# A decoder block on one core: h and hn kept in DRAM, scores in a buffer of their own, the front of a group beside the selection of the last one, a ring of 13 rows

## The chip, the core and the metric

The kernel runs on one core of a Trainium2 chip. The metric is the device time of the whole program in microseconds (us), from the first to the last instruction with what lies around them. Engines: PE (TensorE, matrix products and turns), DVE (VectorE), ACT (ScalarE), POOL (GpSimd) and SP (SyncE, which only asks for copies). Each engine works through its own list in order and waits on semaphores.

## What is computed

1024 tokens of width 1024 pass through one decoder block in float32. Two mixers read the same normalised input, attention over a window of 128 and retention in chunks of 128; their outputs are gated, merged and projected. Behind them stands a layer of 16384 single-neuron experts: each token has 8 heads, each head chooses 16 experts.

```python
h = h + hybrid_mixer(rms_norm(h, norm_mix), ...)          # x -> h
hn = rms_norm(h, norm_ffn)
q = (hn @ w_query)                                        # 8 heads x 2 halves x 128
s1, s2 = q[..., 0] @ sub_keys_1.T, q[..., 1] @ sub_keys_2.T
v1, i1 = top_k(s1, 16); v2, i2 = top_k(s2, 16)
top_score, pick = top_k(v1[..., :, None] + v2[..., None, :], 16)   # of 256 pairs
gate = softmax(top_score)
a = sum(hn * expert_u[index])                             # one row of 1024 per choice
out = sum(gate * gelu(a) * expert_v[index])
return rms_norm(h + out, norm_final)
```

## The kernel before

The tokens are cut into eight tiles of 128 (one token per partition) and four groups of two tiles (`GT = 2`). A group's work up to the choice of experts is its **front**, 102 stages in two lists: `EARLY` (67 stages: the norm, the projections A0 to GR, the two mixers, WO, the second norm, queries and keys of heads 0 and 1, the selection of head 0) and `LATE` (35 stages: queries and keys of heads 2 to 7, then `top`, `pick` and `index` of heads 1 to 7, then the indices turned). `top` and `pick` are rounds of maximum, its place and its removal on DVE; `index` makes expert numbers and gates of them.

Behind the front come the **gathers**, 2048 indirect copies of 128 rows of 4 KB (0.52 MB each), all asked for by POOL (L453) into a ring `rows` of `RING = 10` buffers. For each tile there are 128 of `peer_u`, one per choice: DVE multiplies the row with hn (held in PSUM as `hn_now`) and sums it (L1199). Then GELU and gate on ACT and DVE, and 128 of `peer_v`, one per token: PE multiplies the 128 rows with a column of coefficients and adds into `vsum` (L668). A **unit** is four such gathers. `sum` adds `vsum` to h, `scale` and `store` finish the tile.

The function `program()` writes one list, `PROGRAM`, out of which every engine takes its own instructions in order: u units, each followed by a v unit 35 units behind, and the front's stages spread between them. Below, **position n** is u unit n (0 to 255) with all that stands up to u unit n + 1: front stages first, then the v unit. Group 0's EARLY stands ahead of position 0 and its LATE at positions 0 to 21. For the other groups, with u0 = 64g, EARLY stands at u0 - 55 to u0 - 19 (group 1: 25 to 45) and LATE from u0 - 18 to u0 + 7. LATE's first 12 stages are queries and keys, so selections fill some 18 positions of its 26.

A gather's turn comes when the row ten gathers earlier has been used by DVE (u) or PE (v), so a late stage on either holds POOL. Work between PE and the others goes through four PSUM banks in the program's order. Weights come through two buffers of 2 MB (`wbuf`), asked for on SP, each as soon as the chunk two before it has been used by its last stage.

In SBUF, `xh` holds x and then h of five tiles (`XR = 5`) until the tile is stored; `retT_hn` holds two groups' hn. `scores` and `cands` (256 candidates a head) lie in `vg`, where the values v_r and the gates g_r of retention also lie: a group's `V` waits on ACT for the last `index` of the group before.

## Time and profile before

| | us |
|---|---|
| median of 3 runs (3824.52 to 3836.57) | 3836.39 |
| the profiled execution | 3832.57 |
| its span, first to last instruction | 3830.1 |
| busy: PE, DVE, POOL, ACT | 2209.0, 1984.7, 1959.0, 345.0 |

Busy times overlap, and none of them fills the span. The DMA engines moved 1258 MB. The profile gives what each engine did in any stretch of the span, with the granted clock of PE (1.0 is 2.4 GHz, 0.5 is 1.2 GHz), the mean busy share of the 16 DMA engines and the GB/s they moved. A matmul's end is modelled, so a busy PE is not PE at its peak.

### The profile page before, as it was taken

How to read it: one execution, taken by the hardware profiler on the slowest of the kernel's cores; microseconds unless marked ns; L12 is line 12 of the kernel's file. 1: busy time of each engine (PE TensorE's matmuls, PEld its weight loads, DVE VectorE, ACT ScalarE, POOL GpSimd, SP SyncE). 2: the span in 40 equal slices, each digit the busy share in tenths (PEclk: the TensorE clock that was granted, in tenths of full speed). 3: DMA queues.
4: the chain of work that ended last, by engine and by line, in shares of the span. 5: the costliest groups of instructions: out<-in, count | busy, mean ns of one | idle time of the engine just before them, and what ended most of it. 6: DMA issues, size and time to landing. Idle time of an engine off the chain costs nothing.

```text
span 3830.1 us, 27419 instructions
## 1 busy us (share of the span) xinstructions
PE 2209.0 (58%) x8762; PEld 970.6 (25%) x8762; DVE 1984.7 (52%) x4672; ACT 345.0 (9%) x751; POOL 1959.0 (51%) x2064
## 2 busy tenths in 40 slices
PE   7998005899642468796642468797642333333355
PEld 4546003444410133333310133333310000000011
DVE  2215896443579654534579644434579644444300
ACT  1201000211001011111001001111001000000000
POOL 0001433234566545545666545545666666666665
PEclk9999557999865688898765688898765555555576
DMA  4335666679999989999999989999998999999998
GB/s 153 110 132 189 242 205 254 224 271 339 387 375 332 353 336 376 350 373 389 391 377 335 356 334 378 342 371 391 383 382 329 365 386 381 386 381 385 377 380 343
DMA packets 384430, 1258.49 MB, mean 329 GB/s; under 512 B 34656, under 2 KB 39776, under 8 KB 384288
## 3 DMA queue, kind: packets, MB, share of 16 engines
q0 software_dynamic: 295376, 1075.19, 74.1%
q1 hardware_dynamic: 87760, 177.36, 12.6%
q10 hardware_dynamic: 1152, 4.19, 0.3%
q8 instruction: 71, 1.16, 0.1%
q14 instruction: 71, 0.58, 0.0%
HBM read 1252.42 MB, written 4.19 MB: 328 GB/s over the span
## 4 chain that ended last, share of the span: by engine, by line
PE 40%; DMA 23%; DVE 23%; POOL 7%; issue 7%; ACT 1%; DVEq 0%; POOLq 0%; ACTq 0%; SPq 0%
PE work L467 21%; DMA rows<-in_peer_v,indexT 19%; PE vsum L668 12%; DVE rows L1199 9%; POOL rows L453 7%; DMA rows<-in_peer_u,index_of 4%; PE work L632 3%; PE work L461 1%; DVE vg L874 1%; DVE sel L1161 1%; DVE vg L1157 1%; DVE vg L1149 1%; DVE top_i L872 1%; DVE top_i L878 1%; DVE pick_i L878 1%
## 5 line engine op out<-in xcount | busy, mean ns | idle before, releaser
L1199 DVE CUSTOM_DVE_ANT_0 rows<-rows,hn_now 128x1024 f32<-128x1024 f32 x1024 | 1221.0, 1220 | 835.9 <-DMA rows<-in_peer_u,index_of 805.8
L453 POOL DMA_INDIRECT rows<-in_peer_v,indexT x1024 | 976.5, 954 | 933.8 <-PE vsum L668 663.9
L453 POOL DMA_INDIRECT rows<-in_peer_u,index_of x1024 | 975.5, 953 | 921.5 <-DVEq L1176 370.0
L668 PE MATMUL vsum<-rows,zcoef 128*32 128x512 f32 x4096 | 766.3, 886 | 1144.1 <-DMA rows<-in_peer_v,indexT 1121.4
L467 PE MATMUL work<-wbuf,actT 128*128 128x512 f32 (+1 forms) x1792 | 799.6, 604 | 56.4 <-issue 36.3
L668 PEld LDWEIGHTS vsum<-rows,zcoef 128*32 128x32 f32 x4096 | 152.6, 140 | 1678.7 <-issue 1649.7
L467 PEld LDWEIGHTS work<-wbuf,actT 128*128 128x128 f32 x1792 | 350.7, 200 | 480.6 <-issue 466.1
L632 PE MATMUL work<-actT,wbuf 128*128 128x256 f32 x1024 | 233.7, 387 | 4.8 <-ACTq L803 3.0
L632 PEld LDWEIGHTS work<-actT,wbuf 128*128 128x128 f32 x1024 | 196.2, 194 | 56.4 <-issue 25.4
L461 PE MATMUL work<-const,index_f 128*128 128x128 f32 x8 | 2.8, 449 | 211.1 <-DVEq L1176 211.1
L467 PE MATMUL work<-wbuf,retT_hn 128*128 128x512 f32 x256 | 112.0, 594 | 0.0
L1086 DVE TENSOR_TENSOR qa<-work,qa 128x512 f32<-128x512 f32 x16 | 11.1, 692 | 143.7 <-PE work L467 143.7
L1199 DVE DVE_READ_ACCUMULATOR2_ANT dots<- 128x1 f32 x1024 | 84.9, 83 | 0.0
L467 PE MATMUL work<-wbuf,attT 128*128 128x512 f32 x128 | 67.4, 675 | 10.0 <-DVEq L1061 10.0
L461 PE MATMUL work<-const,retT_hn 128*128 128x128 f32 x128 | 26.0, 370 | 69.2 <-ACT retT_hn L725 58.8
L1218 DVE TENSOR_TENSOR xh<-xh,vsum 128x512 f32<-128x512 f32 x8 | 5.5, 688 | 116.1 <-PE vsum L668 115.7
L467 PEld LDWEIGHTS work<-wbuf,retT_hn 128*128 128x128 f32 x256 | 48.2, 190 | 63.0 <-issue 63.0
L1081 DVE TENSOR_TENSOR qk_m<-qk_m,qa 128x512 f32<-128x512 f32 x16 | 11.1, 693 | 99.0 <-ACTq L792 99.0
L815 ACT ACTIVATE expg<-expg 128x32 f32<-128x32 f32 x32 | 7.3, 229 | 606.5 <-DVEq L1131 606.3
L706 ACT ACTIVATE vg<-work 128x512 f32<-128x512 f32 x64 | 38.2, 596 | 259.2 <-PE work L467 172.4
L1213 DVE COPY zcoef<-dots 128x32 f32<-128x32 f32 x32 | 6.0, 189 | 101.5 <-issue 85.2
L976 DVE TENSOR_TENSOR spare<-work,rot 128x256 f32<-128x256 f32 x16 | 6.8, 425 | 99.3 <-PE work L467 99.3
(163 smaller groups left out, 1587.9 us busy)
## 6 DMA issues: line engine op xcount, KB each, us to landing
wbuf<-in_w_in SPq DMA_DIRECT2D x44, 2048.0 KB, 13.1
wbuf<-in_peer_w_query SPq DMA_DIRECT2D x16, 2048.0 KB, 19.2
wbuf<-in_w_ret_branch SPq DMA_DIRECT2D x8, 2048.0 KB, 8.8
wbuf<-in_w_out SPq DMA_DIRECT2D x8, 2048.0 KB, 16.5
rows<-in_peer_u,index_of POOLq DMA_INDIRECT x1024, 6.3
rows<-in_peer_v,indexT POOLq DMA_INDIRECT x1024, 6.3
wbuf<-in_w_att_branch SPq DMA_DIRECT2D x4, 2048.0 KB, 12.7
xh<-in_x SPq DMA_DIRECT2D x8, 512.0 KB, 13.2
```

The source lines that it names most:

```text
L453: pool.indirect_dma_start(rows[:, n % RING], None, table, bass.IndirectOffsetOnAxis(ap=places, axis=0),).then_inc(row_landed[n % RING], 16)
L461: return pe.transpose(dst, src, ident)
L467: last = pe.matmul(bank[:, 0:cw], lhs[:, k], weights[:, k, c0:c0 + cw], start=(k == 0), stop=(k == steps - 1))
L632: last = pe.matmul(bank[:, half * 256:(half + 1) * 256], w[:, k, c0:c0 + P], actT[:, k], start=(k == 0), stop=(k == KD - 1))
L668: last = pe.matmul(vsum[half][32 * j:32 * j + 32, :], zcoef[:, j, i % 16], rows[:, n % RING, half * CW:(half + 1) * CW], start=(i == 0), s ...
L872: ins = dve.max_index(place[:, 0:8], top[:, 0:8], values)
L874: ins = dve.match_replace(values, top[:, 0:8], values, LOWEST)
L878: ins = dve.max_index(place[:, 8:16], top[:, 8:16], values)
L1149: dve.tensor_tensor(hot_s, part[:, :, :, :].rearrange("p t w s -> p t (w s)").unsqueeze(3).to_broadcast([P, GT, 2 * TOPK, TOPK]), const[:, ...
L1157: ins = dve.tensor_tensor(hot_w, hot_w, top_if[:, tt].unsqueeze(2).to_broadcast([P, 2, TOPK, TOPK]), ALU.mult)
L1161: dve.tensor_reduce(sel[:, :, :, :].rearrange("p t w s -> p t (w s)"), hot_s, AX.X, ALU.add).then_inc(dve_step, 1)
L1199: dve.tensor_tensor_reduce(out=rows[:, n % RING], in0=rows[:, n % RING], in1=hn_now[:], scale=1.0, scalar=0.0, op0=ALU.mult, op1=ALU.add, ...
```

## The change

- `scores` and `cands` have a buffer of their own. `V` no longer waits for the last `index`; the keys of head 0 do.
- `xh` is no buffer any more but the place of g_r, and there is one group's `retT_hn`. x is loaded into hn's place for the norm and again into `xh` ahead of WO. At stage `hT`, ACT copies h and hn to DRAM (`h_dram`, `hn_dram`). `fetch` brings a tile's hn back (`hn_in`) ahead of its `load`, `hfetch` its h (`h_in`) ahead of `sum`.
- The ring has 13 rows.
- Group 1's EARLY begins at position 2 and ends at 27; EARLY of groups 2 and 3 stands at u0 - 84 to u0 - 37, LATE of groups 1 to 3 at u0 - 36 to u0 + 11. So EARLY of a group and LATE of the one before share positions: 0 to 21 for groups 0 and 1, 44 to 75 for 1 and 2, 108 to 139 for 2 and 3.
- The coefficients of v are placed in eight pieces a tile of four columns, before four of eight; `indexT` holds all tiles.
- All buffers of the front lie in one tensor, `arena`, and the buffer for the gathers' descriptors is 4096 bytes a partition instead of the default.
- The list `DENSE` is empty, so what the diff does for its tiles stands nowhere in the program. The gathers' order and arithmetic are unchanged.

```diff
-RING = 10
+RING = 13
 TILES = SEQ // P
 QN = 4
 NU = SLOTS // QN
 LAG = 3
-FIRST_1 = 25
-EARLY_FROM = 9
-LATE_AHEAD = 18
-LATE_INTO = 8
-XR = 5
+EARLY_AHEAD = 84
+LATE_AHEAD = 36
+LATE_INTO = 12
...
-    spread(LATE[:12], 0, 0, 1)
-    spread(LATE[12:], 0, 0, 22)
+            front.setdefault(at[("u", a // NU, a % NU)], []).extend(stages[cut[a - first]:cut[a - first + 1]])
+    spread([("front", 0, s) for s in LATE[:12]], 0, 1)
+    spread([("front", 0, s) for s in LATE[12:]], 0, 22)
     for g in range(1, GROUPS):
         u0 = 2 * g * NU
-        spread_units(EARLY, g, u0 - 2 * NU + (FIRST_1 if g == 1 else EARLY_FROM), u0 - LATE_AHEAD)
-        spread_units(LATE, g, u0 - LATE_AHEAD, u0 + LATE_INTO)
+        spread_units([("front", g, s) for s in EARLY], max(2, u0 - EARLY_AHEAD), u0 - LATE_AHEAD)
+        spread_units([("front", g, s) for s in LATE], u0 - LATE_AHEAD, u0 + LATE_INTO)
     out = [("front", 0, s) for s in EARLY] + [("load", 0, 0)]
+    before = {t: at[("v", t, 0)] - 2 for t in ROWED}
...
+            if i == 16 and tile + 1 < TILES:
+                out.append(("fetch", tile + 1, 0))
...
-            if i % 8 == 0 and i < 24:
-                out.append(("place", tile, i // 8 + 1))
+            if i % 4 == 0 and i < 28:
+                out.append(("place", tile, i // 4 + 1))
...
+            elif i == 20:
+                out.append(("hfetch", tile, 0))
...
-        xh = sb("xh", [P, XR, D])
...
-        indexT = sb("indexT", [P, 2 * GT, SLOTS], U32)
+        indexT = sb("indexT", [P, TILES, SLOTS], U32)
         gate_of = sb("gate_of", [P, 2 * GT, SLOTS])
         dots = sb("dots", [P, 2, SLOTS])
+        coefT = sb("coefT", [P, 2, P])
+        hn_in = sb("hn_in", [P, D])
+        h_in = sb("h_in", [P, D])
...
+                     scores=GT * 2 * PH * NKEY)
+        arena = sb("arena", [P, sum(SIZES.values())])
...
+        xh = g_r
+
         def retT(g):
-            return retT_hn[:, g % 2].rearrange("p (k t) -> p k t", k=KD)
+            return retT_hn.rearrange("p (k t) -> p k t", k=KD)
 
         def hn(tile):
-            return retT_hn[:, (tile // GT) % 2].rearrange("p (t d) -> p t d", t=GT)[:, tile % GT]
-        scores = vg[:, :, :, :].rearrange("p a b d -> p (a b d)").rearrange("p (t s k) -> p t s k", t=GT, s=2 * PH)
-        cands = vg[:, :, :, :].rearrange("p a b d -> p (a b d)").rearrange("p (t h c) -> p t h c", t=GT, h=PH)
+            return retT_hn.rearrange("p (t d) -> p t d", t=GT)[:, tile % GT]
+        scores = in_arena("scores").rearrange("p (t s k) -> p t s k", t=GT, s=2 * PH)
+        cands = in_arena("scores").rearrange("p (t h c) -> p t h c", t=GT, h=PH)
...
-                    if tile >= XR:
-                        sp.wait_ge(out_stored[tile % XR], 16 * (tile // XR))
                     if not is_first(g):
+                        sp.wait_ge(stored[t], 32 * g)
+                        sp.wait_ge(filled, fill_count(g - 1, ("hT", t, 0), 1))
                         sp.wait_ge(dve_made, dve_count(g - 1, ("KR", t, 0), "k"))
                     r0 = tile * P
-                    sp.dma_start(xh[:, tile % XR], x[bass.ds(r0, P), :]).then_inc(x_landed[t], 16)
+                    sp.dma_start(hn(tile), x[bass.ds(r0, P), :]).then_inc(x_landed[t], 16)
...
+                    if name == "WO0":
+                        for t in range(GT):
+                            sp.wait_ge(filled, fill_count(g, ("retT", t, 0), 1))
+                            sp.dma_start(xh[:, t], x[bass.ds((g * GT + t) * P, P), :]).then_inc(x_again[t], 16)
...
-                if i % 8 == 0:
-                    pe.wait_ge(coef_placed, 4 * tile + i // 8 + 1)
+                if i % 4 == 0:
+                    pe.wait_ge(coef_placed, 8 * rowed(tile) + i // 4 + 1)
...
-                    if tile >= 2 * GT:
-                        act.wait_ge(hn_loaded, tile - 2 * GT + 1)
-                    act.activation(hn(tile), xh[:, tile % XR], ACT.Square, accum_out=col(SS + t)).then_inc(act_step, 1)
+                    if g:
+                        act.wait_ge(filled, fill_count(g - 1, ("rmix", GT - 1, 0), 3))
+                    act.activation(v_r[:, t], hn(tile), ACT.Square, accum_out=col(SS + t)).then_inc(act_step, 1)
                     act.wait_ge(act_step, next_step())
                     act.activation(col(RMS + t), col(SS + t), ACT.Sqrt, bias=eps_t[:, 0:1],
                                    scale=1.0 / D).then_inc(act_made, 1)
                     act.wait_ge(dve_made, dve_count(g, stage, "rstd"))
-                    act.activation(hn(tile), xh[:, tile % XR], ACT.Copy, scale=col(RSTD + t)).then_inc(act_made, 1)
+                    act.activation(hn(tile), hn(tile), ACT.Copy, scale=col(RSTD + t)).then_inc(act_made, 1)
...
-                    if not is_first(g):
-                        act.wait_ge(dve_made, dve_count(g - 1, ("index", None, PH - 1), "index"))
...
+                        act.wait_ge(stored[t], 32 * g)
...
+                    tile = g * GT + t
+                    act.wait_ge(dve_made, dve_count(g, ("norm2", t, 0), "hn"))
+                    act.dma_start(h_dram[bass.ds(tile * P, P), :], xh[:, t]).then_inc(stored[t], 16)
+                    act.dma_start(hn_dram[bass.ds(tile * P, P), :], hn(tile)).then_inc(stored[t], 16)
...
+                    if n == 0 and g:
+                        act.wait_ge(dve_made, dve_count(g - 1, ("index", None, PH - 1), "index"))
...
-                    act.activation(hn_now[:], hn(a), ACT.Copy).then_inc(hn_loaded, 1)
+                        act.activation(hn_now[:], hn_in[:], ACT.Copy).then_inc(hn_loaded, 1)
+                    else:
+                        act.wait_ge(dve_made, dve_count(0, ("norm2", 0, 0), "hn"))
+                        act.activation(hn_now[:], hn(0), ACT.Copy).then_inc(hn_loaded, 1)
+                elif kind == "fetch":
+                    act.wait_ge(stored[a % GT], 32 * (a // GT + 1))
+                    act.wait_ge(hn_loaded, a)
+                    act.dma_start(hn_in[:], hn_dram[bass.ds(a * P, P), :]).then_inc(hn_fetched, 16)
+                elif kind == "hfetch":
+                    n = rowed(a)
+                    act.wait_ge(stored[a % GT], 32 * (a // GT + 1))
+                    if n:
+                        act.wait_ge(out_stored, 16 * n)
+                    act.dma_start(h_in[:], h_dram[bass.ds(a * P, P), :]).then_inc(h_fetched, 16)
...
+                        dve.wait_ge(x_again[t], 16 * (g + 1))
+                    hcol = xh[:, t, n * CW:(n + 1) * CW]
...
-                    if 4 * a + b >= 2:
-                        dve.wait_ge(used_pe, 8 * (4 * a + b - 1))
...
+                    if 8 * n + b >= 2:
+                        dve.wait_ge(used_pe, 4 * (8 * n + b - 1))
...
+                    dve.wait_ge(h_fetched, 16 * (rowed(a) + 1))
+                    h = h_in
...
-    nc = _bacc.Bacc("TRN2", target_bir_lowering=False, num_devices=1)
+    nc = _bacc.Bacc("TRN2", target_bir_lowering=False, num_devices=1, dynamic_dma_scratch_size=4096)
```

**How the order moves.** First DVE's list in group 0's selection, around the end of `index` of one head. Before (L1173 makes the gates, L1199 is u's product and the read of its sum, four times, L870 to L878 are the next `top`):

```order
L1171 RECIPROCAL small<-small 128x2
L1173 TENSOR_TENSOR gate_of<-expg,small 128x2x16
L1199 ISA rows,dots<-rows,hn_now 128x1024
L1199 ISA dots 128x1
...
L870 MAX top_v<-vg 128x8 x4
L872 MAX_INDEX top_i<-top_v,vg 128x8 x4
```

The same place of the change, head 2 at position 5 (L1249 gates, L1275 u's product; the names of the front's buffers have become `arena`):

```order
L1247 RECIPROCAL small<-small 128x2
L1249 TENSOR_TENSOR gate_of<-expg,small 128x2x16
L1052 TENSOR_TENSOR arena<-work,arena 128x8x32
L1053 TENSOR_TENSOR arena<-work,arena 128x8x32
L1054 TENSOR_TENSOR arena<-work,arena 128x512
L1056 TENSOR_TENSOR arena<-arena 128x512
L1067 SCALAR_TENSOR_TENSOR arena<-work,const 128x512 x4
L1073 TENSOR_REDUCE small<-arena 128x8
L1075 TENSOR_TENSOR small<-small,sinks 128x8
L1077 TENSOR_TENSOR small<-sinks,small 128x8
L1078 TENSOR_SCALAR small<-small 128x8
L1275 ISA rows,dots<-rows,hn_now 128x1024
```

Between the gates of group 0 and the next products there now stand the rotation of retention's queries and the masking of attention's scores of group 1. The same holds in the overlapped positions of groups 2 and 3, with a v unit on PE behind them.

Then ACT's list at the second norm of group 0's first tile. Before (L795 sum of squares, L797 root, L706 the drain of a turned block):

```order
L795 ACTIVATE retT_hn,small<-xh 128x1024
L797 ACT_TABLE_LOAD
L797 ACTIVATE small<-small,eps_t 128x1
L706 ACTIVATE actT<-work 128x4x128 x2
```

and now, with the two copies ahead of the drain:

```order
L847 ACTIVATE arena,small<-arena 128x1024
L849 ACT_TABLE_LOAD
L849 ACTIVATE small<-small,eps_t 128x1
L854 DMA h_dram<-arena 128x1024
L855 DMA hn_dram<-arena 128x1024
L759 ACTIVATE arena<-work 128x4x128 x2
```

Sixteen such copies go out from ACT; seven fetches of hn (L906) and eight of h (L912) stand further down in the same list, and eight more loads of x (L454) in SP's.

## Rows read from the trace of the kernel before

**Rows 1.** The page's slices: busy tenths of PE, DVE, DMA; GB/s.

```profile
PE   7998005899642468796642468797642333333355
...
DVE  2215896443579654534579644434579644444300
...
DMA  4335666679999989999999989999998999999998
GB/s 153 110 132 189 242 205 254 224 271 339 387 375 332 353 336 376 350 373 389 391 377 335 356 334 378 342 371 391 383 382 329 365 386 381 386 381 385 377 380 343
```

**Rows 2.** DMA: packets; GpSimd's queue (packets, MB, share of 16 engines).

```profile
DMA packets 384430, 1258.49 MB, mean 329 GB/s; under 512 B 34656, under 2 KB 39776, under 8 KB 384288
...
q0 software_dynamic: 295376, 1075.19, 74.1%
```

**Rows 3.** L1199 alone: stretch, length, DVE busy (count), clock, DMA share, GB/s.

```profile
372.70:577.90 205.20, 88.44 (x152) 0.55 0.65 225
...
597.30:980.50 383.20, 98.95 (x170) 0.93 0.75 278
```

**Rows 4.** The gathers alone (L453): the same columns, GpSimd's busy time.

```profile
0.00:349.50 349.50, 3.13 (x4) 0.97 0.36 128
349.50:372.70 23.20, 11.96 (x13) 1.00 1.00 382
372.70:577.90 205.20, 77.12 (x78) 0.55 0.65 225
577.90:597.30 19.40, 12.94 (x14) 0.50 0.82 294
597.30:980.50 383.20, 126.32 (x131) 0.93 0.75 278
...
3072.00:3744.00 672.00, 456.77 (x487) 0.60 1.00 382
```

**Rows 5.** The same stretches, all engines.

```profile
core 0: us, PE busy (x) PEld busy (x) DVE busy (x) ACT busy (x) POOL busy (x), PEclk, DMA share, GB/s
...
372.70:577.90 205.20, 15.21 (x76) 12.80 (x74) 183.35 (x543) 6.61 (x15) 77.12 (x78) 0.55 0.65 225
...
597.30:980.50 383.20, 331.94 (x1125) 168.63 (x1126) 176.47 (x364) 61.93 (x144) 126.32 (x131) 0.93 0.75 278
980.50:1303.20 322.70, 130.58 (x643) 54.65 (x645) 237.75 (x671) 20.27 (x36) 204.66 (x212) 0.65 0.97 363
1303.20:1843.10 539.90, 408.53 (x1545) 185.98 (x1538) 257.72 (x498) 67.92 (x153) 283.52 (x299) 0.87 0.96 364
1843.10:2165.10 322.00, 134.16 (x651) 56.57 (x653) 237.77 (x671) 20.27 (x36) 205.81 (x213) 0.66 0.97 365
2165.10:2707.30 542.20, 410.59 (x1538) 185.30 (x1531) 257.50 (x498) 67.92 (x153) 283.19 (x298) 0.85 0.95 361
2707.30:3055.40 348.10, 145.59 (x705) 60.20 (x707) 252.38 (x697) 17.55 (x32) 226.48 (x237) 0.66 0.96 364
3072.00:3744.00 672.00, 245.47 (x1142) 48.02 (x1146) 252.77 (x428) 11.40 (x21) 456.77 (x487) 0.60 1.00 382
```

**Rows 6.** Waits: PE from 372.7 to 620, GpSimd from 2165.1 to 2707.3.

```profile
PE work L461 <- DVEq L1176: 188.4, 1, 188.4
...
POOL rows L453 <- PE vsum L668: 178.3, 33, 17.2
```

**Rows 7.** The front of group 1, v's products alone (L668): PE, PEld.

```profile
597.30:980.50 383.20, 23.55 (x176) 4.96 (x176) 0.93 0.75 278
```

**Rows 8.** DMA issues: queue, count, KB each, us to landing.

```profile
out<-xh ACTq DMA_DIRECT2D x8, 512.0 KB, 4.1
```

**Rows 9.** Groups of instructions: placing the coefficients.

```profile
L1213 DVE COPY zcoef<-dots 128x32 f32<-128x32 f32 x32 | 6.0, 189 | 101.5 <-issue 85.2 <-PE vsum L668 14.6 <-DVE ka L959 0.6
```

**Rows 10.** GpSimd's gathers, from 384 to 577 and from 3072 to 3744.

```profile
L453 POOL DMA_INDIRECT rows<-in_peer_u,index_of x78 | 77.1, 989 | 132.1 <-DVE dots L1199 87.0 <-DVEq L1176 32.0 <-issue 13.1
...
L453 POOL DMA_INDIRECT rows<-in_peer_v,indexT x288 | 270.3, 939 | 154.6 <-PE vsum L668 87.5 <-issue 67.1
```

More of the change, by code:

```diff
@@ L1 @@
+import itertools
 from contextlib import ExitStack
@@ L77 @@
 LAG = 3
-FIRST_1 = 25
-EARLY_FROM = 9
-LATE_AHEAD = 18
-LATE_INTO = 8
-XR = 5
+EARLY_AHEAD = 84
+LATE_AHEAD = 36
+LATE_INTO = 12
+DENSE = ()
+ROWED = tuple(t for t in range(TILES) if t not in DENSE)
+ND = len(DENSE)
+BG = 8
+NBG = NKEY // BG
+SCAT = P // 4
+DENSE_FROM = 211
 def program():
-    units = []
     total = TILES * NU
-    for a in range(total + NU + LAG):
-        if a < total:
-            units.append(("u", a // NU, a % NU))
-        if a >= NU + LAG:
-            b = a - NU - LAG
-            units.append(("v", b // NU, b % NU))
+    timed = [(a, 0, ("u", a // NU, a % NU)) for a in range(total)]
+    first = [t for t in ROWED if t < 6]
+    count = len(first) * NU
+    for k in range(count):
+        if not DENSE:
+            tau = NU + LAG + k
+        elif k < count - 16:
+            tau = NU + LAG + (192 - NU - LAG) * k / (count - 16)
+        else:
+            tau = 192 + 2 * (k - count + 16)
+        timed.append((tau + 0.5, 1, ("v", first[k // NU], k % NU)))
+    for k in range(2 * NU):
+        timed.append((7 * NU + LAG + k + 0.5, 1, ("v", 6 + k // NU, k % NU)))
+    timed.sort()
+    units = [u for _, _, u in timed]
@@ L96, in program, with spread @@
     at = {u: p for p, u in enumerate(units)}
     front = {}
-    def spread(stages, g, first, end):
-        cut = [len(stages) * (p - first) // (end - first) for p in range(first, end + 1)]
-        for p in range(first, end):
-            front.setdefault(p, []).extend(("front", g, s) for s in stages[cut[p - first]:cut[p - first + 1]])
-    def spread_units(stages, g, first, end):
+    def spread(stages, p0, p1):
+        cut = [len(stages) * (p - p0) // (p1 - p0) for p in range(p0, p1 + 1)]
+        for p in range(p0, p1):
+            front.setdefault(p, []).extend(stages[cut[p - p0]:cut[p - p0 + 1]])
@@ L106, in spread_units @@
+    def spread_units(stages, first, end):
         cut = [len(stages) * (a - first) // (end - first) for a in range(first, end + 1)]
         for a in range(first, end):
-            front.setdefault(at[("u", a // NU, a % NU)], []).extend(
-                ("front", g, s) for s in stages[cut[a - first]:cut[a - first + 1]])
-    spread(LATE[:12], 0, 0, 1)
-    spread(LATE[12:], 0, 0, 22)
+            front.setdefault(at[("u", a // NU, a % NU)], []).extend(stages[cut[a - first]:cut[a - first + 1]])
@@ L147, in stages_in_order @@
 def stages_in_order():
-    return [(a, b) if kind == "front" else (a // GT, ("coef", a, 0)) for kind, a, b in PROGRAM if kind in ("front", "coef")]
+    return [(a, b) if kind == "front" else (0, (kind, a, b)) for kind, a, b in PROGRAM
+            if kind in ("front", "coef", "scat", "dense")]
 def places(made_in):
@@ L318, in build_block @@
         keys_kept = sem("keys_kept")
+        x_again = [sem(f"x_again{t}") for t in range(GT)]
         x_landed = [sem(f"x_landed{t}") for t in range(GT)]
@@ L337, in build_block @@
         out_made = sem("out_made")
-        out_stored = [sem(f"out_stored{b}") for b in range(XR)]
+        out_stored = sem("out_stored")
+        stored = [sem(f"stored{t}") for t in range(GT)]
+        hn_fetched = sem("hn_fetched")
+        h_fetched = sem("h_fetched")
         passed = sem("passed")
@@ L380, in build_block, with rowed @@
                 LAST_USE[name] = s
+        def rowed(tile):
+            return ROWED.index(tile)
         block = ctx.enter_context(nc.Block())
```

140 lines of the change are left out of this document (79 added, 61 removed).

## The prediction, made before the changed kernel ran

> **What bounds the kernel now.** I read the page's slices first. From the tenth slice on the DMA engines are at 8 or 9 tenths, at 329 to 391 GB/s; before that they are not, and PE and DVE take turns: PE is at 0 where DVE is at 8 and 9, then PE at 8 and 9 where DVE is at 3 and 4 [rows 1]. The totals per queue say what fills the DMA engines: the 2048 gathers of expert rows on GpSimd's queue, 1075 MB of 1258 MB [rows 2].
>
> Then I cut the span at positions. Position n is the n-th group of four u gathers, with everything that the program puts behind it. Each u gather is two rows of L1199 on DVE (product, read of the sum), so the counts of [rows 3] give the positions: 152 rows are 76 gathers, 19 positions. In the last stretch, with no front left, 487 gathers (L453) take 672 us at DMA share 1.00: 1.380 us a gather, 8 a position (four u, four v), 11.0 us [rows 4]. That is the bound of everything behind position 46. With weights beside them the slices reach 391 GB/s [rows 1]; I take 385 GB/s as what the 16 DMA engines give.
>
> Three kinds of stretch lie under it [rows 5]:
> - positions 2 to 21 (372.7 to 577.9 us): DVE 183 of 205 us, PE 15, 225 GB/s. DVE does a third of a head's selection behind each four products, 10.8 us a position. PE stands at the turning of group 0's indices, one wait of 188 us [rows 6].
> - positions 25 to 46 (597.3 to 980.5): the front of group 1. PE 332 of 383 us, DVE 176, 278 GB/s. PE is the bound; v's products are only 24 us of it [rows 7].
> - after 980.5: 361 to 365 GB/s in fronts and selections alike. GpSimd is held by PE in the fronts: 33 waits in the front of group 3, 178 us in all, the longest 17.2 us, of which the DMA engines notice part, since ten rows are in flight or in use [rows 6].
>
> Lost against 385 GB/s, length times (1 - rate/385), in the five stretches from 980.5 to 3055.4: 18 + 29 + 17 + 34 + 19 = 117 us [rows 5].
>
> **The change, part by part.**
>
> *The order of the gathers* stays word for word, and so does the arithmetic of the front. What moves is where the front's stages stand between them.
>
> *Group 1's 67 EARLY stages* go from positions 25 to 45 to positions 2 to 27, beside group 0's selection. What can run together: PE needs 383 us for those stages at the pace it shows now (5.7 us a stage, clock 0.93). DVE needs 205 us for positions 2 to 20, 7 x 4.6 = 32 us for the products of the other seven positions (88.4 us for 76 gathers is 1.16 us each, four to a position), and 176.5 - 98.95 = 77 us for the stages: 314 us [rows 3, 5]. If the two overlap wholly, position 28 comes at 373 + 383 = 756 us. If not at all, at 373 + 205 + 383 = 961 us. Both engines are in order and have only four PSUM banks between them, and each exchange can find DVE inside a selection piece of 6 us (10.8 less 4.6), so I take a tenth over the lower end: 421 us, 16.2 us a position, position 28 at 794 us. The lower end is nearer because PE has the longer list, and the shorter one is what has to fit in.
>
> Now compare at equal work. At 980.5 us before has the front of group 1 done, and 240 gathers issued (4 + 13 + 78 + 14 + 131) [rows 4]. After stands at 794 us with the front done and 112 + 13 = 125 gathers issued. The other 115 come at 1.380 us: 159 us. Two chunks of weights of group 1's LATE stages, 4.2 MB, come in the same time, 11 us: 964 us. That is 16 us ahead, and 11 us of weights are already loaded: **-27 us**.
>
> *Fronts spread wider.* EARLY takes 48 positions instead of 37 and LATE 48 instead of 26, so they overlap in 32. PE's 308 us of EARLY (332 - 24 [rows 5, 7]) are 6.4 us a position instead of 8.3. DVE in an overlapped position: 4.6 for u, 21 x 6.2/29 = 4.5 for the selection (21 pieces over the 29 positions that hold them), 77/48 = 1.6 for EARLY: 10.7 us of the 13 us that eight gathers and the weights take (11.0 + 39 MB/48/385). Before it is 4.6 + 21 x 6.2/18 = 11.8 of 11.0 us where selections stand, so DVE alone was the bound there; now neither engine is. But each v unit now waits behind a selection piece as well: DVE does u's product, the piece, then the stage that PE waits for ahead of v.
>
> *Ring of 13 rows.* With a position's eight rows in use, five gathers can be ahead instead of two: 5 x 1.38 = 6.9 us of cover instead of 2.8. An added selection piece costs 6.2 us and the cover grows by 4.1 us, so where both meet they nearly cancel; in the 16 EARLY positions without selections and in those with selections alone the cover is pure gain. I take half of the 117 us as recovered: **-60 us**. Ends: nothing, and all of it (-117).
>
> *h and hn through DRAM.* Copies of 0.52 MB: 8 h and 8 hn out, 7 hn and 8 h in, 8 of x again: 39, 20.4 MB. Six fall in group 0's front, where DMA stands at 0.36, and seven in the stretch at 0.65 to 0.75 [rows 4]; the other 26 meet full DMA engines: 13.6 MB / 385 GB/s = **+35 us**. Its ends: 0 if they fit into gaps, 53 us if none does. A store of this size lands in 4.1 us now [rows 8]; each fetch is asked for 11 to 15 positions ahead of its use, so no latency shows. In ACT's queue they stand ahead of hT's drains; ACT does 62 of the 383 us where it has most to do [rows 5]. On SP x again waits for retT ahead of WO0, which waits for a later stage anyway.
>
> *Costs nothing:* the wait of V on the last selection goes (scores have their own buffer); place is cut in eight pieces a tile instead of four, 32 more memsets and copies of at most 0.19 us each [rows 9], 12 us of DVE over the span, and DVE checks on PE twice as often, each time for a v unit that PE passed a position earlier. If DVE were full these were 12 us. The smaller descriptor buffer (4096 instead of the default) sees at most 13 gathers outstanding; no row prices it. GpSimd needs 0.94 to 0.99 us a gather of the 1.38 [rows 10], so up to 0.39 us more is hidden.
>
> Sum, against the profiled execution's own span: 3830.1 - 27 - 60 + 35 = 3778 us, and 2.5 us lie around the span (3832.6 is its own time): 3780.6, say **3780 us**. The median of the three runs, 3836.4, is 3.8 us above the profiled one; I leave that out.
>
> **A page's rule against the trace.** In [rows 5] the front's stretches move 361 to 364 GB/s, while the stretch without front moves 382, and single slices 391 [rows 1]. So there is something to recover. The Trainium skill, "DMA: Bandwidth & Descriptors", Specifications, gives about 358 GB/s as HBM's limit for one core. By that figure the fronts would be at the limit already, nothing of the 117 us would come back, and the sum would be 3780 + 60 = 3840 us. The trace exceeds the figure in the same execution, so I give that little weight.
>
> **The rivals.**
> - *A. The copies eat the gain.* DMA-bound means bytes count: +35 us, and the stalls come back because the added selection piece takes the ring's new cover. -27 + 35 + 0 = +8: 3841 us. For it: 6.2 against 4.1 us. Against it: the 16 + 16 positions where only one kind of stage stands.
> - *B. Everything overlaps.* Position 28 at 756 us, all 117 us back: 3780 - 38 - 57 = 3685 us. For it: four slices at 387 to 391 GB/s with PE at 6 [rows 1]. Against it: GpSimd's waits for PE exist already without a selection between.
> - *C. The first stretch locks PE and DVE together, and the kernel is slower.* Place: positions 2 to 28. Each EARLY stage that needs an answer of DVE finds it behind four products and a selection piece (10.8 us), and PE's clock sinks with its load: it is 0.93 at 87% busy, 0.65 at 40% [rows 5]. At 20 us a position instead of 16.2, position 28 comes at 893 us, 99 us later: 3879 us. It decides from 18.2 us a position on (52/26 = 2.0 us more than I take; position 28 at 846 us), where the gain is gone. For it: no cover by v there, DVE and PE both near 80% of a position. Against it: the stages are ordered so that an answer is asked for a position later.
> - *D. GpSimd becomes slow beside a busy DVE.* A gather takes it 989 ns where DVE is at 90%, 939 ns where it is at 38% [rows 5, 10]: 50 ns, of 390 to spare. To count it would have to pass 1.38 us; at 1.5 us over 32 x 3 positions that were 8 x 0.12 x 96 = 92 us and 3872 us. The Trainium skill, "SBUF — State Buffer", "SBUF: two separate sides", has the mechanism: DVE in a two-port mode locks GpSimd out of writing descriptors. By this rule more DVE work per position starves the queue; the 50 ns are all that shows of it.
>
> **How the numbers follow.** Chances: the forecast (3730 to 3820) 0.48; B and what lies between (under 3730) 0.16; A (3820 to 3850) 0.14; C 0.20; D 0.02. Forecast and B are faster, with a share of 0.02 of A: 0.66. Within 0.3% (11 us, about what a measurement of this kernel can tell from no change) is most of A: 0.11. Slower: 0.23, C, D and A's upper end. The range leaves a tenth out at each side: 3705 us, most of the way to B, to 3870 us, most of C.
>
> **What would show it.** Right, if: the profile has PE and DVE both at 6 or more in the slices from 373 to 790 us, and no slice of PE at 0; the 112th u product ends near 794 us; the 228th row is used near 965; GB/s in fronts rises to 370 or more; GpSimd's waits for PE shrink from 178 us a front; HBM bytes read grow by 12 MB, written by 8. Wrong, if: position 28 comes past 846 us (C), the fronts stay at 361 to 365 GB/s with 20 MB more (A), or a gather takes GpSimd over 1.2 us (D).

## The result, and the profile after

The changed kernel takes **3597.4 us** (median of 4 runs, 3591.2 to 3599.1) against 3835.4 (4 runs, 3824.5 to 3836.6): a ratio of 0.9382, 95% interval 0.9362 to 0.9403. That is 238 us less, where 3780 us and a range from 3705 us on were forecast. The profiled execution took 3596.8 us.

The page of the changed kernel, its slices and its DMA totals, to be laid beside [rows 1, 2]:

```profile
span 3594.4 us, 27569 instructions
...
PE   7998777956676687555676687555433333333354
...
DVE  2213787665687864454587764454788644444300
...
DMA  4244765779999999999999999999999999999998
GB/s 164 94 144 170 288 230 200 270 300 407 395 386 397 359 405 405 408 407 409 393 382 405 357 405 405 408 407 410 409 405 404 405 407 405 410 407 409 407 410 347
DMA packets 390047, 1279.01 MB, mean 356 GB/s; under 512 B 35280, under 2 KB 40400, under 8 KB 389904
...
HBM read 1264.53 MB, written 12.58 MB: 355 GB/s over the span
```

From the tenth slice on, most read 405 to 410 GB/s. Before, no slice was above 391 and the slices of the last stretch stood at 377 to 386. So the DMA engines, which I took to be full at 385, were not. On the left, PE and DVE are busy in the same slices (the fifth to the ninth: 7, 7, 7, 9, 5 for PE and 7, 8, 7, 6, 6 for DVE), and PE has no slice at 0.

The same kernel cut at positions; all engines, columns as in [rows 5]. The cuts are positions 2, 21, 28, 35, 46, 76, 92, 108, 140, 156, 172 and 204. They lie otherwise than those of before, since stages moved:

```profile
373.40:695.00 321.60, 264.06 (x785) 141.03 (x784) 237.50 (x655) 58.31 (x138) 79.08 (x81) 0.88 0.65 234
695.00:788.20 93.20, 75.94 (x256) 45.61 (x254) 56.19 (x134) 14.14 (x24) 26.92 (x28) 0.91 0.82 309
788.20:821.70 33.50, 8.84 (x30) 7.41 (x31) 32.16 (x57) 3.40 (x5) 23.95 (x26) 0.59 0.90 341
821.70:948.40 126.70, 71.52 (x353) 40.12 (x355) 62.35 (x136) 13.61 (x20) 81.02 (x87) 0.76 1.03 405
948.40:1334.70 386.30, 285.83 (x1117) 123.49 (x1109) 294.16 (x774) 52.52 (x132) 232.63 (x238) 0.86 0.99 386
1334.70:1554.20 219.50, 139.40 (x545) 58.31 (x544) 104.13 (x213) 14.64 (x24) 126.25 (x134) 0.82 1.03 406
1554.20:1722.40 168.20, 101.45 (x473) 54.67 (x473) 81.14 (x144) 12.18 (x21) 115.73 (x124) 0.72 1.03 408
1722.40:2140.30 417.90, 297.12 (x1174) 129.90 (x1173) 311.93 (x828) 60.09 (x143) 248.60 (x256) 0.84 0.99 387
...
2524.60:2864.90 340.30, 116.42 (x536) 23.58 (x539) 262.52 (x720) 12.86 (x23) 243.02 (x257) 0.59 1.02 406
```

Position 28 comes at 788.2 us. From position 35 on, stretches with only EARLY or only LATE run at 405 to 408 GB/s. The two in which the EARLY of one group and the LATE of the one before overlap (the fifth and the eighth row) run at 386 and 387.

The gathers alone, with no front left, as in the last of [rows 4]:

```profile
2880.00:3500.00 620.00, 449.30 (x480) 0.57 1.02 408
```

480 gathers in 620 us are 1.292 us each, against 1.380. PE and DVE do the same as before there; what differs for the gathers is the ring and the descriptor buffer. Two more rows of the page, the DMA issues (queue, kind, count, median us from issue to landing):

```profile
rows<-in_peer_u,index_of POOLq DMA_INDIRECT x1024, 9.0
rows<-in_peer_v,indexT POOLq DMA_INDIRECT x1024, 9.2
```

A gather lands 9 us after its issue. In the kernel before with a smaller descriptor buffer, below, it lands after 6.3. The gathers come faster and each takes longer to land, which points to a queue at the DMA engines that was not there before; the runs with other rings below test it.

### The profile page after: what moved, and what is told of

It reads as the page before. It is cut to its first block, busy times and chain, and to the rows that moved or that the text cites. A ratio compares the mean times of both kernels' runs of the same rounds, so it can differ in the third digit from the quotient of the medians.

```text
span 3594.4 us, 27569 instructions
## 1 busy us (share of the span) xinstructions
PE 2225.6 (62%) x8762; PEld 982.4 (27%) x8762; DVE 1991.6 (55%) x4736; ACT 351.2 (10%) x756; POOL 1954.5 (54%) x2064
## 4 chain that ended last, share of the span: by engine, by line
PE 31%; DMA 30%; POOL 15%; DVE 14%; issue 8%; ACT 1%; DVEq 0%; POOLq 0%; ACTq 0%; SPq 0%
DMA rows<-in_peer_v,indexT 23%; PE work L520 16%; POOL rows L506 15%; PE vsum L721 9%; DMA rows<-in_peer_u,index_of 7%; DVE rows L1275 5%; PE work L685 3%; PE work L514 1%; DVE arena L950 1%; DVE top_i L948 0%; DVE top_i L954 0%; DVE arena L1088 0%; ACT arena L759 0%; PE work L697 0%; DVE pick_i L948 0%
## 5 line engine op out<-in xcount | busy, mean ns | idle before, releaser
L1275 DVE CUSTOM_DVE_ANT_0 rows<-rows,hn_now 128x1024 f32<-128x1024 f32 x1024 | 1225.0, 1219 | 818.7 <-DMA rows<-in_peer_u,index_of 789.0
L520 PE MATMUL work<-arena 128*128 128x512 f32 (+1 forms) x2176 | 964.4, 600 | 47.4 <-DVEq L1072 18.3
L520 PEld LDWEIGHTS work<-arena 128*128 128x128 f32 x2176 | 419.2, 197 | 580.6 <-issue 549.5
L759 ACT ACTIVATE arena<-work 128x512 f32<-128x512 f32 (+1 forms) x256 | 150.3, 587 | 1469.6 <-PE work L520 515.6
L685 PE MATMUL work<-arena 128*128 128x256 f32 x1024 | 245.8, 401 | 9.7 <-issue 8.9
L685 PEld LDWEIGHTS work<-arena 128*128 128x128 f32 x1024 | 205.3, 204 | 66.9 <-issue 36.4
L514 PE MATMUL work<-const,arena 128*128 128x128 f32 x488 | 89.8, 346 | 204.0 <-DVE arena L1097 64.3
L514 PEld LDWEIGHTS work<-const,arena 128*128 128x128 f32 x488 | 75.1, 180 | 243.1 <-DVE arena L1088 68.1
L1275 DVE DVE_READ_ACCUMULATOR2_ANT dots<- 128x1 f32 x1024 | 84.4, 82 | 0.0
L1162 DVE TENSOR_TENSOR arena<-work,arena 128x512 f32<-128x512 f32 x16 | 11.1, 692 | 101.4 <-PE work L520 101.4
L697 PE MATMUL work<-keyT,arena 128*128 128x128 f32 x256 | 39.5, 301 | 12.0 <-ACTq L864 12.0
L697 PEld LDWEIGHTS work<-keyT,arena 128*128 128x128 f32 x256 | 33.2, 203 | 35.2 <-ACTq L864 18.5
L1233 DVE TENSOR_TENSOR arena<-arena,top_if 128x512 f32<-128x512 f32 x64 | 41.4, 688 | 1.1
L1174 DVE TENSOR_TENSOR arena<-work,arena 128x512 f32<-128x512 f32 x16 | 11.0, 690 | 54.6 <-PE work L520 54.6
```

The source lines that it names most:

```text
L514: return pe.transpose(dst, src, ident)
L520: last = pe.matmul(bank[:, 0:cw], lhs[:, k], weights[:, k, c0:c0 + cw], start=(k == 0), stop=(k == steps - 1))
L685: last = pe.matmul(bank[:, half * 256:(half + 1) * 256], w[:, k, c0:c0 + P], actT[:, k], start=(k == 0), stop=(k == KD - 1))
L697: last = pe.matmul(bank[:, i * P:(i + 1) * P], pqT[:, half, tt * P:(tt + 1) * P], keyT[:, half], start=True, stop=True)
L759: act.activation(dst, src, func).then_inc(act_step, 1)
L1233: ins = dve.tensor_tensor(hot_w, hot_w, top_if[:, tt].unsqueeze(2).to_broadcast([P, 2, TOPK, TOPK]), ALU.mult)
```

## Experiments

All times are medians; ratios are to the kernel before on the same chip, with their 95% intervals. The theories: **R**, the ten rows of the ring held the DMA engines below their rate; **P**, the stages' new places made the gain, by giving the engines an even load; **S**, the smaller descriptor buffer made it. The expectations, which are printed as they were written before each run, use the same letters; **U** in two of them is the idea that only whole units of four rows count.

**The kernel before, with the smaller descriptor buffer, and with 13 rows as well.**

```diff
-    nc = _bacc.Bacc("TRN2", target_bir_lowering=False, num_devices=1)
+    nc = _bacc.Bacc("TRN2", target_bir_lowering=False, num_devices=1, dynamic_dma_scratch_size=4096)
-RING = 10
+RING = 13        # the second kernel only
```

> The kernel before with one edit: the buffer for the gathers' descriptors is 4096 bytes a partition instead of the default; ring of 10 rows. Theory R (the number of rows in the ring sets the rate of the gathers): no change, 3835 us, a gather 1.38 us and 380 to 382 GB/s where gathers stand alone, landing after 6.3 us. Rival S (the smaller descriptor buffer itself makes the gathers faster): about 3660 us and 405 to 410 GB/s there.

> The kernel before with the smaller descriptor buffer and RING = 13 in the room that it frees; nothing else. Theory R: a gather comes down from 1.38 to 1.29 us behind position 46; 1808 gathers x 0.088 us = 159 us, and some of the 117 us that the fronts and selections lost come back as well: 3650 us, between 3600 and 3680. Rival S: the same time as the kernel with the smaller buffer alone. Rival P (the rate rose because stages are spread and copies go through DRAM, not by the ring): 3835 us with 382 GB/s where gathers stand alone.

The buffer alone: 3833.9 us, 0.9994 (0.9981 to 1.0007), nothing. With 13 rows: **3682.7 us**, 0.9599 (0.9581 to 0.9618), 153 us less, with no other part of the change. That rules S out and bears R out, though 3682.7 is just outside the 3600 to 3680 us that I had expected. With the buffer alone, the gathers where they stand alone and their landing time, and then the gathers alone with 13 rows:

```profile
3072.00:3744.00 672.00, 458.66 (x489) 0.61 1.00 382
```

```profile
rows<-in_peer_u,index_of POOLq DMA_INDIRECT x1024, 6.3
```

```profile
3000.00:3550.00 550.00, 400.59 (x427) 0.61 1.03 410
```

Position 46 stands at 981.3 us with 13 rows and at 980.5 before: the ring gives nothing until there, where DVE and then PE are the busiest [rows 5], and all of its 153 us behind it.

**The changed kernel with other rings.** `RING = 10`, and 12, 14, 11 and 8 in the same place.

> The changed kernel with RING = 10, all else as changed. Theory R: 380 to 382 GB/s where gathers stand alone, and the whole near what the prediction's sum gave with 385 GB/s, 3780 us, between 3750 and 3810. Rivals S and P: the rate stays at 405 to 410 GB/s, under 3650 us.

> The changed kernel with RING = 12. Theory R in its form of rows in flight (a gather's time where gathers stand alone is what the ring gives, until the DMA engines are full): 1.386 us at 10 rows and 1.294 at 13, so about 1.32 us and 400 GB/s at 12, in all 3620 to 3660 us. Rival U (what counts is whole units of four, three of them in 12): 405 GB/s or more, and at most 20 us above the changed kernel, 3617 us.

> The changed kernel with RING = 14. If the DMA engines are full at 13 (407 to 410 GB/s), gathers that stand alone stay at 1.29 us and only stretches with stalls (positions 46 to 76 and 108 to 140 at 386 to 387 GB/s) gain: 3575 to 3597 us. If they are not, the rate rises again in proportion, by about 0.03 us a gather: 3540 us.

> The changed kernel with RING = 11. With 12, 13 and 14 rows a gather that stands alone takes 1.294 us and lands after 7.7, 9.1 and 10.5 us: 6.0 rows are held by the engines that use them (ring less landing / 1.294) and the rest is in flight. With 10 rows it takes 1.386 us, lands after 6.4 us, 4.6 in flight. Theory R: 11 rows put 5.0 to 5.3 in flight, short of full: 1.31 to 1.34 us a gather, in all 3650 to 3690 us. Rival U (whole units of four): 11 acts like 10, 3740 us.

> The changed kernel with RING = 8, so that one position's eight rows are the whole ring. Theory R: only 2 to 3 rows are in flight while 5 to 6 are held; a copy lands after 5.5 us at the least (small copies in the profile of before), so 1.9 to 2.6 us a gather and 4500 to 5600 us in all. If the rate came from anything but rows in flight, 8 rows cost little against 10, under 3900 us.

| rows | us a gather, alone | landing of a u gather, us | time | ratio (95%) |
|---|---|---|---|---|
| 8 | 1.737 | 6.5 | 4284.1 | 1.1166 (1.1134 to 1.1198) |
| 10 | 1.386 | 6.4 | 3754.1 | 0.9782 (0.9761 to 0.9803) |
| 11 | 1.294 | 7.0 | 3633.5 | 0.9471 (0.9450 to 0.9492) |
| 12 | 1.294 | 7.6 | 3611.5 | 0.9420 (0.9396 to 0.9444) |
| 13 | 1.294 | 9.0 | 3597.4 | 0.9382 (0.9362 to 0.9403) |
| 14 | 1.294 | 10.5 | 3587.7 | 0.9355 (0.9332 to 0.9378) |

The second column is from positions 206 to 250, the third the page's median (of the whole span; v gathers differ by up to 0.8 us from it). The gathers alone in the traces of 8, 10, 11 and 14 rows:

```profile
3450.00:3850.00 400.00, 216.02 (x231) 0.58 0.86 303
```

```profile
3000.00:3600.00 600.00, 406.92 (x433) 0.58 1.00 381
```

```profile
2880.00:3500.00 620.00, 448.55 (x479) 0.58 1.02 408
```

```profile
2880.00:3500.00 620.00, 449.69 (x479) 0.68 1.02 408
```

Read the table from the top. Up to ten rows the landing stays at 6.4 to 6.5 us and the rate grows with the ring: time bought by gathers in flight. From eleven on the rate stays and the landing grows: the DMA engines, or the memory that they read (no run separates the two), are full, and each further row only waits. Landing time over time per gather is the number in flight: 3.7 of 8, 4.6 of 10, 5.4 of 11, 7.0 of 13, 8.1 of 14; the others are in use, 4.3 with eight rows and 5.4 to 6 from ten on. Undoing the ring in the changed kernel costs 157 us, the same as it gives in the kernel before: R. I had expected 12, 11 and 8 rows all to lose more than they do (from 3620, 3650 and 4500 us on): the direction is as R says, the size was off. With 12 rows, 1.294 us and 3611.5 us were what U had said and not R (about 1.32 us); 11 rows then rule U out, since they have the full rate too and do not act like ten (3633.5 us, not 3740). From 11 rows to 14 the time still falls by 46 us at one and the same rate of gathers alone, so this part lies in the stretches where PE or DVE keeps GpSimd waiting: of the 10 us between 13 and 14 rows, 6 are the overlap of positions 46 to 76 (386.3 and 380.4 us, the second shown below).

**Old places in the changed kernel, and only group 1's EARLY in its new one.**

```diff
-        spread_units([("front", g, s) for s in EARLY], max(2, u0 - EARLY_AHEAD), u0 - LATE_AHEAD)
-        spread_units([("front", g, s) for s in LATE], u0 - LATE_AHEAD, u0 + LATE_INTO)
+        # a_oldplaces
+        spread_units([("front", g, s) for s in EARLY], u0 - 2 * NU + (25 if g == 1 else 9), u0 - 18)
+        # a_first_only
+        spread_units([("front", g, s) for s in EARLY], 2 if g == 1 else u0 - 55, 28 if g == 1 else u0 - 18)
+        # both
+        spread_units([("front", g, s) for s in LATE], u0 - 18, u0 + 8)
```

> The changed kernel with the stages of the front at the positions of before (EARLY of group 1 at 25 to 45, the others at u0 - 55 to u0 - 19, LATE at u0 - 18 to u0 + 7); ring of 13, own buffer for the scores and copies through DRAM stay. The prediction's terms: the overlap in the first stretch was worth about 16 us at position 46 and 11 us of weights moved, and less idle in later fronts. Theory R: 35 to 60 us slower than the changed kernel, 3630 to 3660 us, with 405 GB/s or more where gathers stand alone. Rival P: 3780 us or more.

> The changed kernel with the new place for group 1's EARLY alone (positions 2 to 27); all other stages stand where they stood before (EARLY of groups 2 and 3 at u0 - 55 to u0 - 19, LATE at u0 - 18 to u0 + 7). Against the kernel with all old places and a ring of 13 (3716 us, position 46 at 989 us): position 28 at 790 us as in the changed kernel and position 46 at 935 to 945, so 45 to 55 us faster, 3665 us. Then wider spreading of the other groups is worth the remaining 70 us. If the first stretch is worth all of it, 3600 us; if nothing comes through to the end, 3716 us.

Old places: 3716.3 us, 0.9684 (0.9664 to 0.9704). Only group 1's EARLY moved: 3668.9 us, 0.9560 (0.9534 to 0.9585). So the first stretch is worth 47 us and the wider spreading of the rest 72 us (3668.9 to 3597.4). For the old places I had expected 3630 to 3660 us: the places are worth at least twice what I thought (119 us, not 35 to 60). P has a share, half of the 238 us, and R a larger one of 153 to 157; the copies take 34 back. Old places, all engines, the five stretches behind position 46:

```profile
989.50:1303.00 313.50, 127.34 (x627) 52.76 (x627) 237.88 (x679) 19.68 (x35) 199.29 (x207) 0.67 0.97 374
1303.00:1819.00 516.00, 403.78 (x1542) 182.13 (x1543) 258.34 (x506) 67.92 (x153) 288.72 (x305) 0.88 1.00 391
1819.00:2136.60 317.60, 131.03 (x657) 57.02 (x659) 237.95 (x679) 20.28 (x36) 203.09 (x211) 0.66 0.97 373
2136.60:2651.80 515.20, 406.26 (x1542) 184.39 (x1535) 258.02 (x506) 67.93 (x153) 284.78 (x302) 0.88 1.00 389
2651.80:2989.00 337.20, 144.38 (x705) 60.57 (x706) 252.28 (x705) 17.55 (x32) 225.87 (x236) 0.67 0.98 380
```

Length times (1 - rate/408) gives 26 + 22 + 27 + 24 + 23 = 122 us lost here. The same sum over the changed kernel's stretches gives 46 us, 42 of them in the two overlaps. The difference, 76 us, is near the 72 measured. Of the 122, 76 lie in the three stretches of LATE, where no EARLY stood beside the selections (in the first DVE is busy 238 of 314 us, at 374 GB/s). There GpSimd waits for a row that DVE or PE still uses (us, times, longest; positions 46 to 72 with old places):

```profile
POOL rows L505 <- DVE dots L1274: 35.2, 29, 6.8
POOL rows L505 <- PE vsum L720: 26.9, 10, 6.9
```

Spread out, the same selections cost less. That it is DVE's load per position that does it is the reading of these rows; no run changes that load alone.

**More copies.** 32 further stores of 0.52 MB, two more of h and of hn for every tile at `hT`:

```diff
+                    for k in range(2):
+                        act.dma_start(spare_dram[bass.ds((2 * tile + k) * 2 * P, P), :], xh[:, t]).then_inc(stored[t], 16)
+                        act.dma_start(spare_dram[bass.ds((4 * tile + 2 * k + 1) * P, P), :], hn(tile)).then_inc(stored[t], 16)
```

The waits on `stored` count them too (96 in place of 32).

> The changed kernel with 32 more stores of 0.52 MB (two spare copies each of h and of hn of every tile, to DRAM that nothing reads), at stage hT on ACT's queue: 16.8 MB more than the change's own 20.4 MB. If bytes count once the DMA engines are full, the 16 to 24 that fall behind position 28 cost 8.4 to 12.6 MB / 407 GB/s = 21 to 31 us: 3618 to 3628 us. If copies fit into gaps, no change. If the difference of 33 us between the kernel before with 13 rows (3683 us) and the changed kernel with old places (3716 us) is due to new waits and not to bytes, this kernel shows less than 15 us.

3620.8 us, 0.9439 (0.9416 to 0.9463), 23 us more. Where they cost it is read from the positions. Position 46 comes at 954.3 us against 948.4: 184 products of u, two instructions each, lie ahead of it.

```profile
0.00:954.30 954.30, 216.30 (x368) 0.90 0.66 244
```

So of the 25 us between the two profiled executions (3619.3 and 3594.4 us) 6 lie ahead of position 46, where the 16 stores of groups 0 and 1 fall, and 19 behind it, where the other 16 stand. Those are 8.4 MB, 21 us at 407 GB/s: at full engines the price by bytes holds nearly whole, ahead of them most of it is hidden.

**EARLY of group 1 ended later**, with 14 rows: at position 37 and at 43 instead of 27, the groups behind moved to suit (here the first; the second has 44 for 38 and 56 for 51).

```diff
-        spread_units([("front", g, s) for s in EARLY], max(2, u0 - EARLY_AHEAD), u0 - LATE_AHEAD)
-        spread_units([("front", g, s) for s in LATE], u0 - LATE_AHEAD, u0 + LATE_INTO)
+        e0 = {1: 2, 2: 51}.get(g, u0 - 84)
+        e1 = {1: 38}.get(g, u0 - 36)
+        spread_units([("front", g, s) for s in EARLY], e0, e1)
+        spread_units([("front", g, s) for s in LATE], e1, {1: 75}.get(g, u0 + 12))
```

> A version that may beat the changed kernel: RING = 14 and group 1's EARLY spread over positions 2 to 37 instead of 2 to 27, its LATE over 38 to 74, group 2's EARLY from 51. PE has 9 to 11 us a position there instead of 13 to 16, so v's gathers begin before the front is done: position 35 at 795 us instead of 821, and 10 to 25 us less at the end than the 3588 us of 14 rows: 3565 to 3578 us. If group 1's selection and group 2's front then crowd each other, nothing is left: 3588 us or more.

> The same with group 1's EARLY over positions 2 to 43, its LATE over 44 to 74, group 2's EARLY from 56. Position 35 at 775 us; the end 10 to 35 us below 3588 us if positions 56 to 74, where DVE has 12.9 us of work in some 13 us, keep pace; otherwise within 10 us of 3588 us or above.

3609.6 us, 0.9408 (0.9387 to 0.9430), and 3637.4 us, 0.9475 (0.9453 to 0.9497): 22 and 50 us more than with 14 rows alone. Positions 46 to 76, all engines, 14 rows alone and then the first of these:

```profile
947.00:1327.40 380.40, 283.16 (x1116) 123.69 (x1109) 294.24 (x774) 52.54 (x132) 230.66 (x237) 0.86 1.00 392
```

```profile
936.50:1341.40 404.90, 279.49 (x1170) 130.92 (x1173) 300.99 (x810) 66.68 (x149) 232.86 (x241) 0.84 0.95 369
```

The head start of 10 us at position 46 is lost twice over: LATE of group 1 has 37 positions instead of 48, though it shares only 24 of them with EARLY of group 2 instead of 32. That the crowding costs it is argued from the row alone. In the second kernel the stretch takes 446 us. I had expected 3565 to 3578 us of the first if nothing crowded. Of the five sets of places that were run those of the change are the best.

**Gathers of half a row**, with 13 rows and with 10: 2 KB instead of 4 KB a partition, so half of the gathered bytes. The tables are read as rows of 512 numbers, an index then picks the half row of that number, and the other half of each ring buffer stays zero: these two kernels leave out half of the experts' sum and do not compute the block.

```diff
-                    table, places = peer_u, index_of[:, tile % (2 * GT), slot:slot + 1]
+                    table, places = peer_u.rearrange("e (h c) -> (e h) c", h=2), index_of[:, tile % (2 * GT), slot:slot + 1]
...
-                    rows[:, n % RING], None, table, bass.IndirectOffsetOnAxis(ap=places, axis=0),
+                    rows[:, n % RING, 0:CW], None, table, bass.IndirectOffsetOnAxis(ap=places, axis=0),
```

The same edit stands for `peer_v`.

> The changed kernel with gathers of 2 KB a row instead of 4 KB: the tables are read as rows of 512, the other half of each buffer stays zero; all instructions on PE, DVE and GpSimd are as before, half of the gathered bytes and of the experts' sum is left out. If the DMA engines are what gives 1.294 us a gather at 11 to 14 rows, the floor becomes GpSimd's own issue, 0.94 + 0.30 = 1.24 us: about 90 us less behind position 46, 3480 to 3530 us. If GpSimd or the held rows set 1.294 us, no change where gathers stand alone, 3570 to 3600 us.

> The same with RING = 10. If 10 rows are too few because a gather takes 6.4 us to land (4.6 in flight), halving its bytes shortens the landing and 10 rows are enough again: 1.24 to 1.26 us a gather, within 40 us of the kernel with half rows and 13 of them. If the limit at 10 rows is how PE and DVE hold and release rows and not the landing, it stays at 1.386 us a gather and 3700 to 3754 us.

3364.4 us, 0.8773 (0.8755 to 0.8791), and 3436.1 us, 0.8954 (0.8938 to 0.8971). Both missed: the first is over 100 us under the 3480 us that I expected at least, and the second is 72 us behind the first, not within 40. I had counted only the gathers' own 90 us. With full rows the weights and copies behind position 46 wait their turn at full engines as well (share 0.99 to 1.03), which half rows spare; that this is the rest of the 233 us was not tested by itself. Half rows, all engines, 13 rows and then 10:

```profile
2700.00:3250.00 550.00, 210.90 (x1002) 41.88 (x1006) 233.82 (x416) 11.40 (x21) 416.28 (x440) 0.61 0.74 214
```

```profile
2700.00:3250.00 550.00, 198.23 (x888) 38.00 (x883) 272.21 (x484) 7.81 (x13) 414.82 (x438) 0.59 0.73 211
```

Both take 1.25 us a gather, at DMA shares of 0.74 and 0.73. With 13 rows, what GpSimd waited for (us, times, longest):

```profile
POOL rows L507 <- issue: 103.3, 339, 0.3
POOL rows L507 <- DVE dots L1276: 29.8, 98, 0.3
POOL rows L507 <- PE vsum L722: 0.9, 3, 0.3
```

No wait is longer than the 0.30 us that lie between two gathers anyway, so 0.95 us busy and 0.30 between are the 1.25: this is GpSimd's floor. The landing is 3.8 us, so 3.8 / 1.25 = 3.0 gathers in flight are enough, and ten rows no longer bound the last stretch. They still cost 72 us, in the stretches ahead of it. The 1.294 us of a full row is 44 ns above that floor: there the DMA engines bind, but not by much. Halving the bytes saves 3% of the last stretch.

## Why the prediction was wrong

The step that failed is **"I take 385 GB/s as what the 16 DMA engines give"**, and with it "the bound of everything behind position 46". I took the DMA share of 1.00 in [rows 4] for full engines. It was the rate at which ten rows let gathers be in flight. The same column reads 1.00 at 382 GB/s and 1.02 at 408, so it is no share of what they can do. A hint stood in the same trace. There a gather of 0.52 MB lands after 6.3 us, and a copy of 64 KB on the same queue, at the start of the program, after 5.5:

```profile
rows<-in_peer_sub_keys POOLq DMA_DIRECT2D x2, 64.0 KB, 5.5
```

So little of the 6.3 us can have been waiting in a queue, and 6.3 by 1.380 us a gather are only 4.6 in flight, under half the ring. This is hindsight; it took the runs with other rings to show it.

The miss of 183 us splits by `a_ring10`, the changed kernel with the old ten rows: 3754.1 us. 157 us of it go with the three rows, and 26 stand without them. Take the 47 and 34 us of the table below as they are, and the spreading alone is left with 69 us at ten rows, an estimate, as the two were measured with 13. That is near the 60 that I had put down for ring and spreading together. The term that failed is the ring.

The size of it, with the prediction's own formula at 408 GB/s: the five stretches of [rows 5] from 980.5 to 3055.4 lose 36 + 58 + 34 + 62 + 38 = 228 us, and the 672 us of [rows 4] behind them another 43, where by my figure nothing was to be had. The pot was 271 us, not 117. The changed kernel leaves 46 in it, so 225 came out, as much as the 153 by the ring and the 72 by the spreading. I had taken 60.

| term | predicted | measured | by |
|---|---|---|---|
| EARLY of group 1 beside group 0's selection | -27 | -47 | `a_first_only` against `a_oldplaces` |
| ring and spreading together | -60 | -153 and -72 | `b_ring13` and the changed kernel against `a_first_only` |
| copies (with all that costs nothing) | +35 | +34 | `a_oldplaces` against `b_ring13` |
| sum | -52 | -238 | |

- **Position 28**: 794 us predicted, 788.2 measured (789.3 in `a_first_only`). The tenth over the lower end had no row behind it, so that it came out so close is in part luck; rival C (893 us) did not come. PE's granted clock was 0.88 up to position 21, at 82% busy. The sign that I had named, the end of the 112th u product near 794, came at 762, since the last stages of the front stand behind it (224 instructions for 112 products):

```profile
0.00:762.00 762.00, 130.34 (x224) 0.92 0.56 201
```

- **Position 46 at equal work**: 964 us predicted, 948.4 measured. In `a_first_only`, with no LATE stage ahead of it, 929.7 against 989.5 with old places: 60 us. The 60 are the 27, 5 for position 28, 19 because the 115 gathers behind it took 140 us (789.3 to 929.7) and not 159, and 9 by which old places come later than the kernel before (980.5). 47 of them are left at the end. Part of the other 13 are gathers asked for ahead: at position 46 `a_first_only` has 235 issued and `a_oldplaces` 241, and six at 1.294 us are 8 us. The rest stays open.
- **Copies**: right to a microsecond, which is in part luck. The two profiled executions differ by 31 us. 8 of them lie ahead of position 46 (989.5 against 981.3), where I had put nothing, and 23 behind it, where I had put all 35. The reason given, that they meet full engines, is borne out by `a_copies`. HBM bytes read grew by 12.1 MB, written by 8.4.
- **The added selection piece eats the ring's new cover** (the reason for "half", and rival A): half right in kind. Behind position 35 the overlaps are the only stretches left under 400 GB/s, 386 and 387; but that is 42 us in all.
- **Rival B** had the right sign and place, everything overlaps, but its floor of 3685 us was made with the same 385 GB/s. (Of the four slices named for it PE is at 6 in three and at 7 in one.) No case of mine could reach 3597.
- **Rival D**: GpSimd's gathers take 950 and 953 ns over the whole span, where they took 953 and 954 before. It did not come.
- **GpSimd's waits for PE** in the last front fell little, from 178.3 us in 542 [rows 6] to 148.6 in 637. The kernel before with 13 rows has 147.2 us in the same front. With 13 rows the DMA engines have gathers to go on with meanwhile:

```profile
POOL rows L506 <- PE vsum L721: 148.6, 32, 13.3
```

**The page's rule.** 408 to 410 GB/s over 550 to 620 us of one core leave the 358 GB/s of the Trainium skill ("DMA: Bandwidth & Descriptors", Specifications) behind; here the measurement decides. The same page of the Trainium skill, "Where 436 GB/s comes from", has 435 GB/s as the ceiling of the 16 ports. Had I weighed the row of 382 against that ceiling rather than against the 358, I would have asked what keeps it 12% below; the measured 408 is 94% of it.

**Still open.** Why the consumers keep 5.4 to 6 rows in use, when a product takes DVE 1.22 us, is read from no run. No run has more than 14 rows, so whether the 10 us from 13 to 14 would go on is not known. Whether the full rate is set by the DMA engines or by the memory behind them stays open too.

**The best version** is the changed kernel with 14 rows: 3587.7 us, 0.9355 (0.9332 to 0.9378). Its interval overlaps with that of 13 rows, so it is ahead of the kernel before for certain and of the changed one by the trend of the table only.

## To carry to other kernels

A stretch that is steady at a high DMA share is not yet bound by the DMA engines. Divide the median landing time by the time per transfer: that is how many are in flight. The number alone does not tell what bounds (here it is the ring less the rows in use, at ten rows and at 13). One run with a row more and one with a row less tells: where the rate grows and the landing stays, the ring is the bound; where the landing grows and the rate stays, the engines are full. Only then take the rate as a cap, and redo every term that was computed with it.

## What the runs showed of the hardware

- One core takes in 408 to 410 GB/s, steadily, with indirect gathers of 128 rows of 4 KB; it needs 11 buffers here for it. Ten give 381 to 382, eight 303.
- The DMA share of the profile reads 1.00 at 382 GB/s, where a longer ring still brings more, and goes above 1: 1.03 at 410 GB/s.
- GpSimd's issue of a gather of 128 rows has a floor of 1.25 us with rows of 2 KB (0.95 busy, 0.30 between). With rows of 4 KB it is busy for 0.94 us in the last stretch (449.3 us for 480).
- A descriptor buffer of 4096 bytes a partition costs no time with ten rows in the ring (0.9994, 0.9981 to 1.0007). With up to 14 rows the gathers keep 1.294 us; a larger buffer was not run beside them.
